# Delta layer: gate columns ahead of value columns, a compact diagonal solve, and squares summed on 32-column tiles

### What is the reference?

```python
def gated_deltanet_mixer(x, w_in, conv_w, a_log, dt_bias, norm_w, w_out):
    proj = x @ w_in
    qkv, z, a, b = jnp.split(proj, [A_CONV_CH, A_CONV_CH + A_V, A_CONV_CH + A_V + A_HEADS], axis=-1)
    qkv = jax.nn.silu(causal_depthwise_conv(qkv, conv_w))
    q, k, v = jnp.split(qkv, [A_QK, 2 * A_QK], axis=-1)
    q = l2norm(q.reshape(...)) * (A_DK ** -0.5)
    k = l2norm(k.reshape(...))
    ...
    o = chunked_gated_delta_rule(q, k, v, g, beta)
    o = rms_norm_f32(o, norm_w) * jax.nn.silu(z.reshape(...))
    return o.reshape(bsz, t_len, A_V) @ w_out

def chunked_gated_delta_rule(q, k, v, g, beta):
    ...
    kk = jnp.einsum('bhncd,bhnsd->bhncs', k, k)
    m = jnp.where(strict, beta[..., :, None] * kk * decay, 0.0)
    a_mat = m + jnp.eye(A_CHUNK)
    u = triangular_solve(a_mat, beta[..., None] * v)
    w = triangular_solve(a_mat, (beta * jnp.exp(g))[..., None] * k)
    ...
```

### Which lines change?

Gate columns come right after the query and key columns, and the value columns last, with the steps of the inverse between them. The key products are multiplied with the decays without the row scales; the diagonal blocks are scaled into a compact tile `Nd` of 32 columns for each matrix, on all 128 partitions, and one transpose takes the place of four. The solved blocks are turned twice on VectorE, into `Td` and `TdT`, and copied into place by ScalarE and GpSimd; the turning of T on TensorE is gone. The squares of four tiles are summed by four products, each on its own 32 columns of TensorE, and two transposes bring the sums to rows. The first weight load is split in two. The block products of different tiles alternate instead of running in rows of sixteen.

```diff
+        fill("zz", 4, low4)
...
+        fill("vch", 8, low4)
...
+            sp.dma_start(slot(0)[:, :, 0:256], first[:, :, 0:256]).then_inc(ld_first, 16)
+            sp.dma_start(slot(0)[:, :, 256:512], first[:, :, 256:512]).then_inc(ring_loaded[0], 16)
...
-            def ssq(t):
-                pe.wait_ge(Sm["sq_ready"], t + 1)
-                for tt in range(TT):
-                    at_ = 16 * tt + t
-                    last = pe.matmul(ps("ssq")[:, at_:at_ + 1], sq[:, t % 4, tt * P:(tt + 1) * P], ones[:, 0:1],
-                                     start=True, stop=True)
+            def ssq(b):
+                pe.wait_ge(Sm["sq_ready"], 4 * b + 4)
+                for g_ in range(4):
+                    ins = pe.matmul(ps("ssq")[32 * g_:32 * g_ + 32, 0:T], strip[:, 3 - b:35 - b], sq[:, (4 * b + g_) % 8, :],
+                                    start=b == 0, stop=b == 3)
+                    ins.then_inc(Sm["sq_used"], 1)
...
+            pe.wait_ge(Sm["silu_done"], 12)
+            raw_products("kk", 8, 0)
+            raw_products("kk", 8, 2)
+            gate_rows(0, (0, 1))
+            ssq(3)
...
+            raw_products("kk", 8, 1)
+            raw_products("kk", 8, 3)
+            gate_rows(0, (2,))
+            wait_emptied(pe, "ssq")
+            transposes("ssqT", 0, [sq[:, 0, tt * P:(tt + 1) * P] for tt in range(TT)])
+            gate_rows(0, (3, 4, 5, 6, 7))
+            pe.wait_ge(Sm["dm_ready"], 4)
+            for b in range(4):
+                transposes("dtr", b, [Dm[:, 4 * b + j, :] for j in range(4)])
+            for i in (1, 2, 3):
+                gate_rows(i, range(KC))
...
-            def turn_T(b):
-                pe.wait_ge(Sm["T_ready"], 4)
-                transposes("ttr", b, [Ti[:, 4 * b + j, :] for j in range(4)])
...
+            pe.wait_ge(Sm["T_ready"], 2)
+            pe.wait_ge(Sm["n_ready"], 4)
...
+            for m in range(16):
+                for i, a in enumerate((0, 64)):
+                    b = a + BLK
+                    last = pe.matmul(ps("p5", i)[a:a + BLK, m * BLK:(m + 1) * BLK], Nm[b:b + BLK, m, a:a + BLK],
+                                     TdT[b:b + BLK, m, :], start=True, stop=True)
...
+            v_tile(0)
...
+            for m in range(16):
+                last = pe.matmul(ps("t5")[BLK:2 * BLK, m * BLK:(m + 1) * BLK], P5[0:BLK, m, :], Td[0:BLK, m, :],
+                                 start=True, stop=True)
...
+            v_tile(1)
...
+                halves("p6", i, lambda m: Nm[64:P, m, 0:64], lambda m: TiT[64:P, m, 64:P])
+            v_tile(2)
...
+                halves("tt6", i, lambda m: Ti[0:64, m, 0:64], lambda m: P6[0:64, m, :])
+            v_tile(3)
+            raw_products("kq", 0, 0)
+            v_tile(4)
+            raw_products("kq", 0, 1)
+            v_tile(5)
+            turn_v(0)
+            turn_v(2)
+            v_tile(6)
+            v_tile(7)
             for b in range(2, 4):
                 raw_products("kq", 0, b)
...
                 transposes("ktr", i, [qkT[:, 8 + 4 * i + j, 0:P] for j in range(4)])
...
+            turn_v(1)
+            turn_v(3)
...
-            before_fill(pe, "o0", 0)
-            stay_warm(3, 4)
...
             # ScalarE, from the second diagonal copies on
+            silu(16)
...
+            silu(17)
...
+            silu(18)
...
+            silu(19)
+            silu(20)
+            act.wait_ge(Sm["bk_ready"], 1)
+            take_turned_v(0)
+            take_turned_v(2)
+            for t in range(21, 24):
+                silu(t)
+            take_turned_v(1)
+            take_turned_v(3)
...
             # VectorE
-            for q in range(4):
-                at_ = q * BLK
-                last = dve.transpose(NT[at_:at_ + BLK, :, :].rearrange("p a b -> p (a b)"),
-                                     Nm[at_:at_ + BLK, :, at_:at_ + BLK].rearrange("p m l -> p l m").unsqueeze(2)
-                                     .to_broadcast([BLK, BLK, 2, 16]))
+            for q in range(3):
+                a = q * BLK
+                last = dve.tensor_tensor(Nd[a:a + BLK, :, :], Nm[a:a + BLK, :, a:a + BLK], nbf[a:a + BLK, :].unsqueeze(2).to_broadcast([BLK, 16, BLK]),
+                                         ALU.mult)
...
+            dve.transpose(NT[:, :, :].rearrange("p a b -> p (a b)"),
+                          Nd.rearrange("p m l -> p l m").unsqueeze(2).to_broadcast([P, BLK, 2, 16]))\
+                .then_inc(Sm["n_turned"], 1)
...
-            for q in range(4):
-                at_ = q * BLK
-                dve.transpose(Ti[at_:at_ + BLK, :, at_:at_ + BLK].rearrange("p m (j u) -> p j u m", u=2),
-                              X[at_:at_ + BLK, :, :].rearrange("p i j -> p j i")).then_inc(Sm["T_ready"], 1)
+            dve.transpose(Td.rearrange("p m (j u) -> p j u m", u=2), X[:, :, :].rearrange("p i j -> p j i"))\
+                .then_inc(Sm["T_ready"], 1)
+            dve.transpose(TdT.rearrange("p a b -> p (a b)"), Td.rearrange("p a b -> p (a b)")).then_inc(Sm["T_ready"], 1)
```

More of the change, by code:

```diff
@@ L76, in constants @@
     put(C_LOWS, r > c)
-    for n in range(7):
-        s = 1 << n
-        put(C_LEV + n, (r // (2 * s) == c // (2 * s)) & (r // s % 2 == 1) & (c // s % 2 == 0))
+    out[:, C_STRIP + 3] = 1.0
     put(C_ALPHA, ALPHA * (r == c))
@@ L167, in build @@
         vT = oN[:, :, :].rearrange("p a (b c) -> p (a b) c", b=4)
-        sq = view(6144, 4, T)
+        conv2 = view(6144, 4, T)
+        sq = view(6144, 8, T)
         PT = xT[:, :, :].rearrange("p a (b c) -> p (a b) c", b=2)
-        NT = view(17408, BLK, BLK)
-        X = view(18432, BLK, BLK // 2)
-        outer = view(18944, BLK * BLK // 4)
+        NT = view(4096, BLK, BLK)
+        X = view(5120, BLK, BLK // 2)
+        outer = view(5632, BLK * BLK // 4)
+        Nd = view(8704, 16, BLK)
+        Td = view(9216, 16, BLK)
+        TdT = view(9728, 16, BLK)
+        P5 = view(10240, 16, BLK)
+        P6 = view(10240, 16, 2 * BLK)
         S = view(15360, HA, P)
@@ L266, in build @@
         fill("lnc", 1, (4,))
-        fill("vch", 8, low4)
[L268 to L278, removed]
+        order.extend((("kk", 0, 5), ("kk", 2, 6)))
+        fill("zz", 4, low4)
+        order.extend((("kk", 1, 4), ("kk", 3, 5)))
+        fill("ssqT", 1, (6,))
+        fill("dtr", 4, (7, 4, 5, 6))
+        fill("p5", 2, (7, 4))
+        fill("vch", 8, low4)
+        fill("t5", 1, (5,))
+        fill("tt5", 2, (6, 7))
+        fill("p6", 2, (4, 5))
+        fill("tt6", 2, (6, 7))
+        order.extend((("kq", 0, 4), ("kq", 1, 5), ("vtr", 0, 6), ("vtr", 2, 7), ("kq", 2, 4), ("kq", 3, 5)))
         fill("ktr", 2, (6, 7))
+        order.extend((("vtr", 1, 4), ("vtr", 3, 5)))
         fill("vn0", 2, (6, 7))
@@ L433, in _ @@
             sp.dma_start(xN[:, :, :], x[0].rearrange("(t p) d -> p t d", p=P)).then_inc(ld_x, 16)
-            for n in range(8):
-                stream(BASE_A + n, w_cols(a_w_in[0], 512 * n))
+            first = w_cols(a_w_in[0], 0)
+            sp.dma_start(slot(0)[:, :, 0:256], first[:, :, 0:256]).then_inc(ld_first, 16)
+            sp.dma_start(slot(0)[:, :, 256:512], first[:, :, 256:512]).then_inc(ring_loaded[0], 16)
+            for n in range(1, 8):
+                stream(BASE_A + n, w_cols(a_w_in[0], 512 * (n if n < 4 else n + 2 if n < 6 else n - 2)))
             for n in range(2):
@@ L627, in _ @@
                     columns("qk2", 4 * (n % 2) + ct, n, ct)
-                    ssq(4 * n - 2 + ct)
-                    if n == 2 and ct == 1:
-                        sum_gates()
+                    if ct == 1:
+                        ssq(n - 1)
+                        if n == 2:
+                            sum_gates()
             pe.wait_ge(ld_lnr, 32)
@@ L643, in raw_products @@
                 filled(last, name, b)
[L645 to L656, removed]
@@ L658, in turn_T, with gate_rows @@
-            def turn_T(b):
-                pe.wait_ge(Sm["T_ready"], 4)
-                transposes("ttr", b, [Ti[:, 4 * b + j, :] for j in range(4)])
             def turn_v(i):
                 tt, hg = i // 2, i % 2
-                pe.wait_ge(Sm["silu_done"], 24)
+                pe.wait_ge(Sm["silu_done"], 20 + 4 * hg)
                 transposes("vtr", i, [vT[:, 4 * hg + j, tt * P:(tt + 1) * P] for j in range(4)])
-            for i in range(4):
-                n, tt = 6 + i // 2, i % 2
+            def gate_rows(i, kcs):
+                n, tt = 4 + i // 2, i % 2
@@ L670, in _ @@
                 after_load(pe, n)
[L671 to L688, removed]
+                if kcs[0] == 0:
+                    before_fill(pe, "zz", i)
@@ new lines, in gate_rows @@
+                for kc in kcs:
+                    last = pe.matmul(ps("zz", i)[:, :], xT[:, kc, tt * P:(tt + 1) * P], slot(n)[:, kc, :],
+                                     start=kc == 0, stop=kc == KC - 1)
+                if kcs[-1] == KC - 1:
+                    filled(last, "zz", i)
+            pe.wait_ge(Sm["silu_done"], 12)
```

(167 more changed lines are left out.)

106 lines of the change are left out of this document (35 added, 71 removed).

### Where does the old version spend its time?

The page is one execution under the profiler, slowest core; times in us unless marked ns, Lnnn a source line. Parts: engine busy times, 40 slices in busy tenths (PEclk is TensorE's granted clock), DMA queues, the critical chain, the costliest instruction groups (busy, mean ns, idle before and its releaser), DMA issues.

```text
span 925.2 us, 10748 instructions
## 1 busy us (share of the span) xinstructions
PE 867.7 (94%) x4248; PEld 499.1 (54%) x4248; DVE 275.3 (30%) x762; ACT 173.8 (19%) x403; POOL 51.8 (6%) x46
## 2 busy tenths in 40 slices
PE   6999996989999999998988999999999999998993
PEld 5888853964744344433435858655743444433431
DVE  2455584361512121121115114441612111121114
ACT  1341231230201010110002104552211011101001
POOL 0020100220200000000001400010200000000001
PEclk9999997999999999999999999999899999999997
DMA  9934231245769799999999540206999699999971
GB/s 331 381 129 174 99 127 55 93 172 191 265 222 386 263 346 384 397 392 395 393 397 384 181 172 16 92 24 245 399 333 382 261 359 384 395 393 394 395 302 46
DMA packets 107940, 248.71 MB, mean 269 GB/s; under 512 B 4920, under 2 KB 5504, under 8 KB 107904
## 3 DMA queue, kind: packets, MB, share of 16 engines
q1 hardware_dynamic: 102768, 241.18, 70.3%
q0 software_dynamic: 1456, 5.26, 1.7%
q10 hardware_dynamic: 3680, 1.77, 0.7%
HBM read 247.13 MB, written 1.06 MB: 268 GB/s over the span
## 4 chain that ended last, share of the span: by engine, by line
PE 77%; DMA 11%; DVE 6%; SPq 3%; issue 2%; POOL 1%; ACT 0%; POOLq 0%; PEldq 0%; DVEq 0%
PE bank L842 20%; PE bank L559 16%; DMA ring<-in_moe_w_up 10%; PE bank L874 9%; PE bank L824 5%; PE bank L883 5%; PE bank L1053 3%; PE bank L780 3%; SPq L444 3%; PE bank L568 2%; PE bank L533 2%; PE bank L539 2%; PE bank L1041 1%; DMA ring<-in_a_w_in 1%; PE bank L728 1%
## 5 line engine op out<-in xcount | busy, mean ns | idle before, releaser
L842 PE MATMUL bank<-ring,arena 128*64 128x512 f32 x960 | 215.2, 602 | 12.5 <-DMA ring<-in_moe_w_up 12.5
L1099 ACT ACTIVATE arena<-bank 128x512 f32<-128x512 f32 (+5 forms) x151 | 74.6, 499 | 559.3 <-PE bank L842 231.8
L842 PEld LDWEIGHTS bank<-ring,arena 128*64 128x64 f32 x960 | 70.9, 138 | 146.7 <-issue 145.2
L559 PE MATMUL bank<-xT,ring 128*128 128x256 f32 x640 | 147.8, 388 | 1.1 <-DMA ring<-in_a_w_in 0.7
L559 PEld LDWEIGHTS bank<-xT,ring 128*128 128x128 f32 x640 | 122.0, 194 | 18.6 <-issue 1.5
L874 PE MATMUL bank<-ring,arena 128*64 128x512 f32 x448 | 101.7, 596 | 2.0 <-DVE arena L1765 2.0
L1765 DVE COPY arena<-bank 64x512 f32<-64x512 f32 x32 | 22.2, 694 | 175.0 <-PE bank L874 175.0
L824 PEld LDWEIGHTS bank<-arena,xN 128*128 128x128 f32 x512 | 60.5, 192 | 8.3 <-issue 5.7
L824 PE MATMUL bank<-arena,xN 128*128 128x128 f32 x512 | 62.4, 276 | 1.4 <-ACT arena L1099 1.4
L874 PEld LDWEIGHTS bank<-ring,arena 128*64 128x64 f32 x448 | 31.1, 137 | 59.8 <-issue 56.0
L883 PE MATMUL bank<-arena 128*128 128x512 f32 x128 | 57.8, 594 | 1.6 <-DVE arena L1765 1.6
(11 more groups left out here) (200 smaller groups left out, 687.3 us busy)
## 6 DMA issues: line engine op xcount, KB each, us to landing
ring<-in_moe_w_gate SPq DMA_DIRECT2D x30, 2048.0 KB, 14.6
ring<-in_moe_w_up SPq DMA_DIRECT2D x30, 2048.0 KB, 16.3
ring<-in_moe_w_down SPq DMA_DIRECT2D x28, 2048.0 KB, 16.8
ring<-in_a_w_in SPq DMA_DIRECT2D x8, 2048.0 KB, 20.9
ring<-in_b_w_kv SPq DMA_DIRECT2D x4, 2048.0 KB, 22.0
ring<-in_a_w_out SPq DMA_DIRECT2D x2, 2048.0 KB, 8.4
arena<-in_moe_w_gate SPq DMA_DIRECT2D x2, 2048.0 KB, 8.4
arena<-in_moe_w_up SPq DMA_DIRECT2D x2, 2048.0 KB, 15.8
```

Source lines behind the costliest of these rows:

```text
L559: last = pe.matmul(ps(name, i)[:, 0:T], slot(n)[:, kc, ct * P:(ct + 1) * P], xT[:, kc, :], start=kc == 0, stop=kc == KC - 1)
L842: last = pe.matmul(GU[par][64 * half:64 * half + 64, :], xeT[:, kc, par * CAP:(par + 1) * CAP], w[:, :, kc, 256 * half:256 * half + 256], ...
L1099: return act.activation(out_, in_, f, **kw)
```

### How long did it take before?

| what | value |
|---|---|
| median of three runs | 931.57 us (927.35 to 934.08) |
| the profiled execution | 927.29 us, span 925.2 us |
| TensorE busy in the span | 867.7 us (94%) |
| VectorE busy | 275.3 us (30%) |
| ScalarE busy | 173.8 us (19%) |
| GpSimd busy | 51.8 us (6%) |
| mean granted TensorE clock | 0.972 of full |
| the change's stage in the span | up to about 190 us |

### What was predicted before the run?

TensorE was taken to set the pace, standing 8.1 us for VectorE's solve. Savings of 19.7 us (stand, clock, turn, warming, squares), less 3 us added and about 2 given back, net some 15 us: 916.5 us, range 909 to 924.

### What happened to the run time?

Run time went down by 2.7%.

| | before | after |
|---|---|---|
| median | 931.37 us (4 runs, 927.35 to 934.08) | 906.33 us (4 runs, 902.74 to 908.89) |
| ratio | | 0.9731, 95% interval 0.9698 to 0.9764 |
| profiled execution | 927.29 us, span 925.2 us | 908.89 us, span 906.6 us |
| mean granted clock in it | 0.972 | 0.983 |
| TensorE busy | 867.7 us | 853.4 us |

The kernel is 25.0 us faster by the medians. The two profiled executions differ by 18.4 us, all of it ahead of the mixer's output projection: behind that point both need about 719.5 us. The other 6.6 us are split by the runs' own times: the profiled execution of the kernel before is 4.1 us quicker than its median and the fastest of its four, and that of the changed kernel is 2.6 us slower than its median and the slowest of its four.

A forecast was written before the change was run, and what follows sets the result against it.

The forecast's parts named there:

- The solve: VectorE's diagonal solve, about 25 us with scales and turns, hides behind some 30 us of TensorE work, removing 8.1 us.
- the lower clock behind the stand: TensorE's lowered clock after waiting for the diagonal solve: about 1 us, to go with the wait.
- the turn of the inverse: TensorE's turning of the solved inverse, to be taken out: 3.7 us saved.
- the list of what TensorE loses: TensorE work taken out: turning the inverse 3.7 us, three warming products 1.5 us, sixteen sums of squares 5.4 us.
- the warming products: Three warming products on TensorE, to be taken out: 1.5 us saved.
- the squares: Sixteen sums of squares on TensorE go, 5.4 us; new 32-column products and two transposes add 3 us (2.3 to 7.5).
- The term for the end of the stage: Last value tiles pass convolution, SiLU, turn and scaling before the state products begin: about 2 us given back.
- The way to a slower kernel that was named: Four inverse steps each wait some 4 us (16 us) while tiles serialise: about 935 us; chance of slower 0.03.
- what follows the stage moves as a whole: After the stage, expert weight loads follow TensorE's progress and the DMA queue is empty, so the some 15 us survives.

The follow-up runs named there:

- a second trace: The kernel before, unchanged, run and profiled once more: ratio 1.0009 (0.9973 to 1.0046), profiled execution 934.97 us, output projection starting at 212.24 us.
- Another trace: The changed kernel with its 32x32 block products back in runs of sixteen on one part of TensorE: 909.02 us (4 runs), output projection starting at 186.07 us.

### Why was the prediction wrong?

The prediction was 916.5 us, range 909 to 924; the kernel took 906.33 us. The direction and the main cause were right, the size was not: 15 us were forecast, 25 came. The main cause is that the diagonal solve on VectorE now runs behind the gate tiles, so that TensorE stands for 0.8 us in place of 8.1 before it needs the inverse, and keeps its clock. With the wait for the solve put back ahead of the last gate tile in the changed kernel the output projection of the mixer started 8.5 us later. With the solve in the kernel before cut short, so that its stand went away, it started 10.2 us earlier. That is some 10 us of the gain, its largest part.

The solve. The prediction said that the 8.1 us in which TensorE stands go, since VectorE needs about 25 us from the last keys' product and TensorE has 30 us of work. TensorE had 28 us, and VectorE needed 29: the scales and the compact tile took 5.1 us in place of 3, and the solve 19.7 in place of 18. So 0.8 us of the stand stayed and 7.3 us came from it. The prediction also put the lower clock behind the stand at 1 us. In the kernel before the clock read 0.50 from 147 to 156 us; the gate tile there lost 0.9 us, and the turn of the inverse, taken at its 3.7 us as work, was 1.9 us of work slowed to half. That part of the sum came out, under another name: stand, clock and turn were put at 12.8 us and gave about 11.7. The Trainium skill says in "TensorE: Matmul & The Clock Gate", section "HAM oscillation", that waits which leave TensorE idle throttle it again, so that the next work starts cold. The traces agree: behind each stand of 7.6 to 8.1 us the clock read 0.50 to 0.52.

The step that failed first is the list of what TensorE loses. It held the turn, the warming products and the squares, and took the block products as unchanged. They were not: on alternating 32x32 parts of TensorE they overlap. Counted to the start of what follows, the first group of block products of the inverse (`p5`) went from 2.04 to 1.13 us and the second (`t5` with `tt5`) from 4.04 to 1.13, together 3.8 us; the latter group also has a quarter fewer products. With the order of the kernel before, runs of sixteen on one part, put back in the changed kernel the stage was 2.7 us longer. The diff showed the new order of the loops, and the sixty-four passes of 0.19 us each that fit in 2.1 us in the trace before showed that their spacing is what counts; the question what alternating does to it was not asked. The squares had been allowed for: forecast 3 us for the new ones, measured 2.6. The Trainium skill, same page, section "Measured speedup vs the span model", gives 2.38 times for three column tiles of 512 columns; here four column tiles of 256 columns ran 3.1 times as fast as one after another (4 x 0.445 us in 0.57 us).

The second missed term is the clock behind the block products. In the kernel before the small block products follow each other with only a few products of queries and keys between, and the clock drops to half at 170 us, although TensorE was busy for all of the 10 us before. That lost 1.6 us in the first trace, where it lasted 3 to 4 us, and a further 6.4 us in a second trace, where it lasted 17. With twelve full-size products put between them in the kernel before the clock stayed at 1.00, and 6.2 us of added work cost 2.95 us in the median (0 to 5 us). In the changed kernel a value tile stands between each step of the inverse and the clock stays up. With the four tiles moved ahead of the blocks it fell again and the stage was 5.3 us longer, which holds some 2 us of new waits beside the clock. The trace before had the warning: in stretches of 10 us the clock read 0.83 at 170 to 180 us. The prediction read only the fall at the stand. The same page of the Trainium skill says in "What's actually happening" that the throttle is set by how busy TensorE has recently been. For the fall at the stand the traces agree; at the second fall the profile shows TensorE busy throughout, and no idle time told of it.

The term for the end of the stage was too large: 2 us were given to the turned value tiles, and TensorE waited 0.2 and 0.2 us. The way to a slower kernel that was named, four steps of the inverse that each wait some 4 us, did not come: no step of it waited in the changed kernel, as the value tiles fill the time. That what follows the stage moves as a whole was right, with 719.5 us behind the start in both traces. Lost on the other side was about 2.2 us in the first 60 us of the profiled execution after the change, against the trace before: products ran slow up to 19 us and the clock was at half from 32 to 38 us. Another trace with the same instructions there was 3.85 us quicker. These runs do not show that loss to be an effect of the change.

The sum of the two traces: stand 7.3, clock behind it 2.6, the turn at full clock 1.75, warming 1.5, squares 2.8, block products 3.8, clock behind them 1.6, less 2.2 at the start, is 19.15 us against 18.4 measured; the 0.75 us between them are not assigned. The step from 18.4 to the 25.0 us of the medians has two sides. On the side of the kernel before, 4.1 us: its other executions were slower than the traced one, and the longer low clock behind the block products is the likely reason, since the runs spread over 10 us and, with the full-size products that keep the clock up, over only 3. On the side of the changed kernel, 2.6 us: its other executions were quicker than the traced one, and a smaller loss of clock in the first 60 us would give that. Neither was seen in a trace of those executions, so this last part is likely and not shown. Why the fall lasts 4 us in one execution and 17 in the next stays open.

### What carries over to other kernels?

A stretch of small block products is a good place to put full tiles that are needed anyway: here they filled the waits between dependent steps, and TensorE's clock stayed at 1.00. When a term of a sum is a duration read beside a low clock, halve it first and book the rest as clock, and look for every low-clock stretch of the stage, not only for the one behind an idle gap. And see where the traced execution stands among its runs: here the trace before was the fastest of four and the trace after the slowest of four, so the two traces showed 18.4 us of a gain of 25.0. Where loops over independent tiles change their nesting, price the products by their spacing and not by their count.

### What did the hardware show?

The clock fell without an idle gap. From 160 to 170 us TensorE was busy in the whole of the stretch in the first trace of the kernel before (9.87 of 10 us in the second), with some 200 passes, most of them of 32x32, and then ran at half clock for 3 to 17 us. With full-size products between the small ones it did not.

The clock column can miss a fall. In the changed kernel the stretches (us, TensorE busy, clock, DMA share, GB/s)

```profile
14.70:16.70 2.00, 2.00 (x7) 1.00 1.10 357
16.70:18.70 2.00, 2.00 (x7) 1.00 1.10 358
18.70:20.70 2.00, 2.00 (x11) 1.00 1.12 363
```

show 7 passes in 2 us and then 11, all at a listed clock of 1.00; only the pace of the instructions tells that the first ones ran slow. In the kernel before the column reads 0.51 from 14.7 to 16.7 us, for 6 passes.

VectorE's transpose of 128x1024 takes 2.03 us, and that of 32x1024 took 1.94 us: four times the partitions cost 0.09 us, so joining four turns into one saved 5.8 us of VectorE. And VectorE was slow while GpSimd worked beside it. In the changed kernel's timeline

```profile
96.70 4.03 POOL L2012 TENSOR_TENSOR arena<-arena,small 128x512 f32<-128x512 f32 x4 [1.32 <-DVE arena L1562]
...
98.72 1.06 DVE L1575 TENSOR_TENSOR arena<-arena 128x31 f32<-128x31 f32 x1
...
99.81 0.98 DVE L1577 TENSOR_TENSOR arena<-arena 128x31 f32<-128x31 f32 x1
...
100.83 0.19 DVE L1575 TENSOR_TENSOR arena<-arena 128x30 f32<-128x30 f32 x1
```

the first product and the first sum of the solve took 1.06 and 0.98 us, and 0.19 us as soon as GpSimd was done; before, with GpSimd idle there, they took 0.19 and 0.21. That is 1.6 us of the chain that ends in the remaining 0.8 us stand. It was not tried without GpSimd, so the cause is argued from the timing alone.
